# A two-block transformer kernel: router matmuls in column halves, routing on the chosen group's 8 logits, decay parameters computed among the experts

## The diff under test

The router's matmuls come in pairs. Even feature tiles write rows 0 to 63 of the sum and odd ones rows 64 to 127, with weights padded from 36 to 64 columns; a matmul with the 0/1 matrix `fold` adds the two halves and turns them in one step. The pairs run ahead of `out` tiles 3, 5 and 7, and the last one behind all tiles, with the first `turn_h` ahead of it. The turned logits come right behind the row sums, and the other `turn_h` behind them. ScalarE's part of `turn_h` is a step of its own (`rows_h`), behind its share of `row_sums`. In `route`, the chosen group's 8 logits are summed out of the 32, and the two maxima and their one-hot vectors are found on 8 columns instead of 32. `M` is spread back to 32 columns ahead of `rank`, the two one-hot matrices behind it. `place` is done in fewer VectorE operations: the count is read in place, constants are folded, and both rows are found with one multiply and one reduction. The computation of `lam` moves: ScalarE's two operations into `route`, VectorE's 21 to the end of the first pair of experts.

```diff
@@ -181,21 +182,20 @@
     step("evict", "r", 3)
     step("silu", 3, 4)
     step("mix", 3)
-    step("lam")
     for n in range(KD):
-        if n > 1:
-            step("router", n - 2)
+        if n > 1 and n % 2:
+            step("router", n // 2 - 1)
         tile("out", n)
         step("square", 1, n)
-    step("router", KD - 2)
-    step("router", KD - 1)
+    job("turn_h", 0, 0)
+    step("router", KD // 2 - 1)
     job("row_sums")
-    job("turn_h", 0, 0)
-    job("turn_h", 0, 1)
     job("turn_logits")
-    for t in range(1, TT):
+    for t in range(TT):
         for half in range(2):
-            job("turn_h", t, half)
+            if (t, half) != (0, 0):
+                job("turn_h", t, half)
+            step("rows_h", t, half)
     for n in range(3):
         job("ple", n)
@@ -432,7 +432,7 @@
-        w_router = view(slot[3], 0, KD, 36)
+        w_router = view(slot[3], 0, KD, 64)
...
-        wk32b = view(slot[3], 1296, TT, 32)
-        oh = [view(slot[3], 1424 + 128 * k, TT, 32) for k in range(2)]
+        ranked = view(slot[3], 1296, TT, 32)
+        oh = view(slot[3], 1424, 2, TT, 32)
...
-        cnt, nb, dd = (view(slot[3], 2192 + 32 * i, 32) for i in range(3))
+        w8, w8b, both8, *oh8 = (view(slot[3], 1968 + 32 * i, TT, 8) for i in range(5))
+        nb, dd = (view(slot[3], 2224 + 32 * i, 32) for i in range(2))
@@ -1194,13 +1195,16 @@
                         pe.wait_ge(diag_done, 2 * pr + hh + 1)
                         end(nc.tensor.matmul(o, C("ones"), osq[:, hh, :], start=True, stop=True))
                 elif kind == "router":
-                    k = arg[0]
-                    if k == 0:
+                    pair = arg[0]
+                    if pair == 0:
                         pe.wait_ge(mem_std, 1)
                         pe.wait_ge(ld["router"], 16)
-                    pe.wait_ge(xg_ready, k + 1)
-                    ins = nc.tensor.matmul(ps_[0:36, 7, :], w_router[:, k, :], hT[:, k, :], start=(k == 0), stop=(k == KD - 1))
-                    if k == KD - 1:
+                    pe.wait_ge(xg_ready, 2 * pair + 2)
+                    for side in range(2):
+                        k = 2 * pair + side
+                        ins = nc.tensor.matmul(ps_[64 * side:64 * side + 64, 7, :], w_router[:, k, :], hT[:, k, :], start=(pair == 0),
+                                               stop=(k >= KD - 2))
+                    if pair == KD // 2 - 1:
                         ins.then_inc(routed, 1)
                 elif kind == "row_sums":
                     o = begin(st)
@@ -1212,11 +1216,12 @@
                     o = begin(st)
                     pe.wait_ge(logits_done, 1)
                     for t in range(TT):
-                        ins = nc.tensor.transpose(o[:, t * 36:(t + 1) * 36], logits[0:36, t * P:(t + 1) * P], C("ident")[0:36, 0:36])
+                        ins = nc.tensor.matmul(o[:, t * 36:(t + 1) * 36], logits[:, t * P:(t + 1) * P], C("fold"), start=True, stop=True)
                     end(ins)
                 elif kind == "turn_h":
                     t, half = arg
                     o = begin(st)
+                    pe.wait_ge(xg_ready, 4 * half + 4)
                     for j in range(4):
                         ins = nc.tensor.transpose(o[:, j * P:(j + 1) * P], hT[:, 4 * half + j, t * P:(t + 1) * P], C("ident"))
                     end(ins)
@@ -1609,9 +1614,6 @@
                 elif kind == "mem_sum":
                     act.wait_ge(mem_sum, 1)
                     root(mem_rstd, ps_[:, 7, 0:NM], D).then_inc(mem_std, 1)
-                elif kind == "lam":
-                    link(fn(lw[0], prm[:, GAINS["lru_lambda_2"][0]:GAINS["lru_lambda_2"][1]], ACT.Abs))
-                    fn(lw[1], lw[0], ACT.Exp, scale=-1.0).then_inc(lam_exp, 1)
                 elif kind == "evict":
                     name, n = arg
                     if arg in NORMED:
@@ -1812,22 +1814,23 @@
                         nc.scalar.preload_act_table_set("sqrt_and_others")
                         fn(before_b, C("before"), ACT.Copy)
                         fn(ones_b, C("ones"), ACT.Copy)
-                    if arg[0] == KD - 1:
+                    if arg[0] == KD // 2 - 1:
                         act.wait_ge(routed, 1)
-                        fn(logits[0:36, :], ps_[0:36, 7, :], ACT.Copy).then_inc(logits_done, 1)
+                        fn(logits, ps_[:, 7, :], ACT.Copy).then_inc(logits_done, 1)
                 elif kind == "row_sums":
                     finished(act, st)
                     ins = frees(root(row_rstd, bank(st)[:, 0:TT], D), st)
                     taken(act, st)
                     act.sem_inc(std_done, 1)
-                elif kind == "turn_h":
+                elif kind == "rows_h":
                     t, half = arg
-                    finished(act, st)
+                    job = ("turn_h", t, half)
+                    finished(act, job)
                     cols = slice(half * 512, half * 512 + 512)
                     if (t, half) == (0, 0):
                         act.wait_ge(row_ready, 1)
-                    fn(htok_high[:, t, cols], bank(st), ACT.Copy, scale=row_rstd[:, t:t + 1])
-                    frees(fn(htok[:, t, cols], bank(st), ACT.Copy, scale=row_rstd[:, t:t + 1]), st)
+                    fn(htok_high[:, t, cols], bank(job), ACT.Copy, scale=row_rstd[:, t:t + 1])
+                    frees(fn(htok[:, t, cols], bank(job), ACT.Copy, scale=row_rstd[:, t:t + 1]), job)
                 elif kind == "ple":
                     finished(act, st)
                     frees(fn(ple_out[arg[0]], bank(st), ACT.Copy), st)
@@ -1836,6 +1839,8 @@
                     fn(w4e, w4, ACT.Exp).then_inc(r_exp, 1)
                     act.wait_ge(r_e2in, 1)
                     fn(col[5], col[4], ACT.Exp).then_inc(r_e2, 1)
+                    link(fn(lw[0], prm[:, GAINS["lru_lambda_2"][0]:GAINS["lru_lambda_2"][1]], ACT.Abs))
+                    fn(lw[1], lw[0], ACT.Exp, scale=-1.0).then_inc(lam_exp, 1)
                 elif kind == "moe":
                     def rows_in(m, q):
 
@@ -2044,22 +2049,6 @@
                 elif kind == "mem_sum":
                     dve.wait_ge(mem_std, 1)
                     link(v.reciprocal(mem_rstd, mem_rstd))
-                elif kind == "lam":
-                    dve.wait_ge(lam_exp, 1)
-                    link(v.tensor_scalar(lw[2], lw[1], 2.0, None, ALU.add))
-                    link(v.reciprocal(lw[2], lw[2]))
-                    link(v.tensor_tensor(lw[3], lw[1], lw[2], ALU.mult))
-                    link(v.tensor_tensor(lw[4], lw[3], lw[3], ALU.mult))
-                    link(v.tensor_scalar(lw[5], lw[4], 1.0 / 17, 1.0 / 15, ALU.mult, ALU.add))
-                    for d in (13, 11, 9, 7, 5, 3, 1):
-                        link(v.tensor_tensor(lw[5], lw[5], lw[4], ALU.mult))
-                        link(v.tensor_scalar(lw[5], lw[5], 1.0 / d, None, ALU.add))
-                    link(v.scalar_tensor_tensor(out=lw[5], in0=lw[5], scalar=2.0, in1=lw[3], op0=ALU.mult, op1=ALU.mult))
-                    link(v.tensor_scalar(lw[0], lam, -1.0, 0.0, ALU.mult, ALU.max))
-                    link(v.tensor_tensor(lw[5], lw[5], lw[0], ALU.add))
-                    v.tensor_scalar(nsp8, lw[5], -8.0, None, ALU.mult)
-                    v.tensor_scalar(nsp16, lw[5], -16.0, None, ALU.mult)
-                    v.tensor_scalar(sp8, lw[5], 8.0, None, ALU.mult).then_inc(lam_done, 1)
@@ -2317,46 +2306,47 @@
                     link(v.tensor_scalar(w4c, w4, 0.0, None, ALU.is_ge))
                     pick_first(w4b, w4c, rows(C("first4")), w4c, col[2])
 
-                    link(v.tensor_scalar(w4b, w4b, -1.0, BIG, ALU.add, ALU.mult))
-                    link(v.tensor_tensor(wk32.rearrange("p t (g e) -> p t g e", g=4),
-                                         lg[:, :, 4:36].rearrange("p t (g e) -> p t g e", g=4),
-                                         w4b.unsqueeze(3).to_broadcast([P, TT, 4, 8]), ALU.add))
-
+                    by_group = w4b.unsqueeze(3).to_broadcast([P, TT, 4, 8])
+
+                    def grouped(x):
+
+                        return x.rearrange("p t (g e) -> p t g e", g=4)
+
+                    def spread(x):
+
+                        return x.unsqueeze(2).to_broadcast([P, TT, 4, 8])
+
+                    link(v.tensor_tensor(grouped(wk32), grouped(lg[:, :, 4:36]), by_group, ALU.mult))
+                    link(v.tensor_reduce(w8, wk32.rearrange("p t (g e) -> p t e g", g=4), AX, ALU.add))
                     for k in range(2):
-                        link(v.tensor_reduce(col[2 + k], wk32, AX, ALU.max))
-                        link(v.tensor_tensor(wk32b, wk32, each(col[2 + k], 32), ALU.is_ge))
-                        pick_first(oh[k], wk32b, rows(C("first32")), wk32b, col[6])
+                        link(v.tensor_reduce(col[2 + k], w8, AX, ALU.max))
+                        link(v.tensor_tensor(w8b, w8, each(col[2 + k], 8), ALU.is_ge))
```

(67 more changed lines are left out.)

## The computation

```python
def rmsnorm_2(x, g):
    x32 = x.astype(jnp.float32)
    y = x32 * lax.rsqrt(jnp.mean(x32 * x32, axis=-1, keepdims=True) + NORM_EPS)
    return (y * g.astype(jnp.float32)).astype(x.dtype)

def hierarchical_moe(h, w_rg, b_rg, w_re, b_re, w_gate, w_up, w_down):
    ...
    xt = h.reshape(t_tok, d)                                        # 512 tokens x 1024
    lg = jnp.einsum('td,dg->tg', xt, w_rg).astype(f32) + b_rg.astype(f32)          # 4 groups
    g_sel = jnp.argmax(lg, axis=-1)
    p_group = jnp.take_along_axis(jax.nn.softmax(lg, axis=-1), g_sel[:, None], axis=-1)
    le = jnp.einsum('td,gde->tge', xt, w_re).astype(f32) + b_re.astype(f32)        # 4 x 8 experts
    le = jnp.take_along_axis(le, g_sel[:, None, None], axis=1)[:, 0]
    le_top, e_loc = lax.top_k(le, MOE_TOPK)                         # top 2
    gates = p_group * jax.nn.softmax(le_top, axis=-1)
    expert = (g_sel[:, None] * EXPERTS_PER_GROUP + e_loc).astype(jnp.int32)
    ...  # rows are sorted by expert into blocks; each expert is a SwiGLU MLP; results are added by weight

# first block, its end
    x = x + jnp.einsum('bse,ed->bsd', mix, w_out[l])
    x = x + hierarchical_moe(rmsnorm(x, ffn_norm_g[l]), ...)
# second block, inside rg_lru, the only user of the decay parameters
    log_a = -LRU_C * r * jax.nn.softplus(-lam.astype(jnp.float32))
```

## The kernel as it stood

| | |
|---|---|
| time, median of 3 runs | 1732.8 us (1732.21 to 1733.33) |
| profiled execution, its own time | 1731.78 us |
| span of the profiled execution | 1729.8 us |
| mean granted TensorE clock | 0.996 of full speed |
| TensorE busy (PE) | 1691.6 us, 98% of the span |
| VectorE busy (DVE) | 695.9 us, 40% |
| ScalarE busy (ACT) | 604.4 us, 35% |
| GpSimd busy (POOL) | 580.1 us, 34% |
| share of the chain that ended last | PE 89%, DVE 6%, ACT 2%, issue 1%, POOL 1% |

### Its profile

The page is one execution under the profiler, slowest core; times in us unless marked ns, Lnnn a source line. Parts: engine busy times, 40 slices in busy tenths (PEclk is TensorE's granted clock), DMA queues, the critical chain, the costliest instruction groups (busy, mean ns, idle before and its releaser), DMA issues.

```text
span 1729.8 us, 19935 instructions
## 1 busy us (share of the span) xinstructions
PE 1691.6 (98%) x8092; PEld 1172.6 (68%) x8092; DVE 695.9 (40%) x1119; ACT 604.4 (35%) x779; POOL 580.1 (34%) x280
## 2 busy tenths in 40 slices
PE   8999999999999999999999999999999999999998
PEld 5777765344434443437788877777788888888885
DVE  6766535333343333348651023333344421212145
ACT  5665435111000100024751255554333432323233
POOL 2331234122112202014334435554454443434342
PEclk9999999999999999999999999999999999999998
DMA  5221265899999999973212111112242222222301
GB/s 215 74 74 50 78 242 195 369 420 421 421 421 422 421 421 420 422 314 122 78 69 98 49 49 49 49 49 98 90 154 98 97 98 97 98 97 98 124 23 49
DMA packets 79068, 312.74 MB, mean 181 GB/s; under 512 B 3168, under 2 KB 6656, under 8 KB 54272
## 3 DMA queue, kind: packets, MB, share of 16 engines
q1 hardware_dynamic: 78416, 309.85, 46.0%
q0 software_dynamic: 272, 1.05, 0.2%
q10 hardware_dynamic: 288, 0.52, 0.1%
HBM read 307.22 MB, written 4.19 MB: 180 GB/s over the span
## 4 chain that ended last, share of the span: by engine, by line
PE 89%; DVE 6%; ACT 2%; issue 1%; POOL 1%; DMA 0%; POOLq 0%; SPq 0%; DVEq 0%; ACTq 0%
PE ps L928 44%; PE ps L1313 13%; PE ps L980 7%; PE ps L1337 7%; PE ps L1266 4%; PE ps L926 3%; PE ps L1463 2%; PE ps L1282 2%; PE ps L1283 1%; PE ps L1448 1%; PE ps L1506 1%; PE ps L1430 1%; DVE sb_xT L2406 1%; DVE sb_h_low L2124 1%; ACT sb_slot L1556 1%
## 5 line engine op out<-in xcount | busy, mean ns | idle before, releaser
L851 POOL TENSOR_TENSOR sb_w_parts<-sb_slot,sb_w_parts 128x2048 fp32r<-128x2048 f32 x59 | 274.8, 4659 | 379.1 <-ACT sb_w_parts L1556 379.1
L928 PE MATMUL ps<-sb_h_high,sb_w_parts 128*128 128x512 f32 x1120 | 268.3, 392 | 0.0
L928 PEld LDWEIGHTS ps<-sb_h_high,sb_w_parts 128*128 128x128 f32 x1120 | 210.1, 188 | 47.0 <-issue 3.1
L1556 ACT ACTIVATE sb_w_parts<-sb_slot 128x2048 fp32r<-128x2048 f32 x59 | 112.8, 1913 | 195.7 <-PE ps L928 186.8
L1313 PE MATMUL ps<-sb_slot,sb_hT 128*64 128x512 f32 x768 | 171.1, 594 | 0.0
L928 PE MATMUL ps<-sb_hidden_high,sb_w_parts 128*128 128x512 f32 x704 | 165.0, 389 | 0.0
L928 PEld LDWEIGHTS ps<-sb_hidden_high,sb_w_parts 128*128 128x128 f32 x704 | 132.1, 188 | 27.5
L815 POOL TENSOR_TENSOR sb_tile_parts<-sb_slot,sb_tile_parts 128x1024 fp32r<-128x1024 f32 x32 | 78.5, 2456 | 180.6 <-ACT sb_tile_parts L1556 180.6
L928 PE MATMUL ps<-sb_h_low,sb_w_parts 128*128 128x512 f32 x560 | 138.0, 389 | 0.0
L1313 PEld LDWEIGHTS ps<-sb_slot,sb_hT 128*64 128x64 f32 x768 | 53.5, 137 | 106.2 <-issue 106.2
L837 POOL TENSOR_SCALAR sb_chosen<-sb_cst,sb_small 128x256 fp32r<-128x256 f32 x28 | 25.3, 921 | 293.5 <-PE ps L1266 293.5
(11 more groups left out here) (344 smaller groups left out, 2682.3 us busy)
## 6 DMA issues: line engine op xcount, KB each, us to landing
sb_slot<-w_up SPq DMA_DIRECT2D x24, 2048.0 KB, 14.7
sb_slot<-w_gate SPq DMA_DIRECT2D x24, 2048.0 KB, 14.6
sb_slot<-w_down SPq DMA_DIRECT2D x21, 2048.0 KB, 15.3
sb_slot<-w_in SPq DMA_DIRECT2D x14, 2048.0 KB, 7.9
sb_R<-w_down SPq DMA_DIRECT2D x11, 2048.0 KB, 15.2
sb_slot<-tiles SPq DMA_DIRECT2D x32, 512.0 KB, 3.4
sb_R<-w_gate SPq DMA_DIRECT2D x8, 2048.0 KB, 14.3
sb_R<-w_up SPq DMA_DIRECT2D x8, 2048.0 KB, 15.1
```

The costliest lines, as they stand in the source:

```text
L851: nc.gpsimd.tensor_tensor(low, raw_part(g), high.bitcast(F32), ALU.subtract).then_inc(w_low, 1)
L928: ins = nc.tensor.matmul(o, w[:, k, at:at + P], h[:, k, :], start=first, stop=last)
L1556: return nc.scalar.activation(dst, src, f, **kw)
```

## Forecast, written ahead of the run

TensorE was taken to bound the kernel nearly everywhere, except from the last `out` tiles to the first gather, where other engines' chains do. Moving the gather 5.9 us earlier gave 1732.8 - 5.9 = 1726.9 us, range 1724.9 to 1729.3.

## Timing with the edit

The edit saved 0.53% of the run time.

| | before | after |
|---|---|---|
| time, median of 6 runs each | 1732.28 us (1731.81 to 1733.33) | 1723.19 us (1721.5 to 1725.07) |
| ratio, 95% interval | | 0.9947 (0.9936 to 0.9958) |
| profiled execution, its own time | 1731.78 us | 1724.52 us |
| its span | 1729.8 us | 1722.7 us |
| mean granted clock of timed runs | 0.9967 and 0.9966 (17 and 12 runs beside the experiments) | 0.9955 (6 runs) |

What follows compares the result with a forecast made beforehand.

Steps and rivals of the forecast that it cites:

- The decay parameters held up the first `out` tiles: First `out` tiles: without `lam` ahead, ScalarE waits only for the first tile; the low part comes about 2.4 us earlier.
- The router in column halves: Router ahead of the last `out` tile's end: a pair costs about 0.98 us, five products become three, saving 2.0 us.
- TensorE's own queue becomes the limit behind the row sums: Row sums at 266.0 to gather: TensorE work lasts to 285.4, evictions perhaps 0.3; gather moves from 291.63 to about 285.7.
- The VectorE chain itself: Routing: early turned logits save 0.8 us, 8-column chains and merged operations about 2.5 more; `chosen` ready near 284.5.
- The sum was taken over the changed stretch alone: Whole kernel: only the gather's 5.9 us gain counts and should reach the end, 1732.8 - 5.9 = 1726.9 us.
- the forecast named for a slower kernel: Router halves don't overlap, weights arrive no earlier, decay operations delay experts' output: 1734.5 us; chance 0.02 for over 0.2% slower.

## Looking back

### Why the prediction was right in direction and wrong in size

The changed kernel took 1723.19 us; the forecast was 1726.9 us, within 1724.9 to 1729.3. The main cause of the measured outcome is that the serial chains ahead of the first experts got shorter: by the traces the experts' first matmuls start 8.09 us earlier (294.88 instead of 302.97 us), of which 7.0 come from the moved and shortened work and 1.1 from where tiles lie in memory. The step that failed is the sum: it took it that nothing outside the changed chains gets faster, and tiles that moved in memory brought about 2.5 us in all. Step by step:

- **The decay parameters held up the first `out` tiles: right.** The forecast was 2.4 us. With the two ScalarE and 25 VectorE operations (the forecast counted 21) put back alone, ScalarE's split of the next weights came 2.54 us later. In their new place they cost nothing seen: they ran from 312.5 to 317.3 us in a gap of VectorE, which had its next work at 320.6.

- **The router in column halves: right, 2.0 us forecast, 2.2 measured.** From the second part of the third `out` tile to the row sums the kernel before took 40.67 us (229.76 to 270.43) and the changed one at the old layout 38.50 (228.44 to 266.94). A pair of feature tiles takes 1.01 us; with both summed into one half it takes 1.86 us and the experts start 3.36 us later. The trace agrees with the Trainium skill, "TensorE: Matmul & The Clock Gate", part 3 ("Packing small matmuls — row/col tiling"), by which matmuls with few weight columns run at the same time once their outputs start in different column groups. The 0.2 us missed fit the switches between router and tile matmuls, which are fewer: two tiles in a row take 11.40 us at the old layout, where a single one took 5.79. The kernel with both products in one half measured 1725.83 us.

- **TensorE's own queue becomes the limit behind the row sums: right, but its length was mis-sized.** The forecast gave this part 1.5 us, of 21.2 us ahead of the gather 19.7 should be left (its terms add up to 19.6). The chain after has 19.2 us (264.58 to 283.78), and the gather itself is 0.25 us shorter as it follows without a gap: 2.24 us in all up to the experts. With the old 32-column chains put back, 1.83 us of it were lost again and VectorE released the gather. The terms that were too long are the transposes (3.09 us, not 3.3), the products either side of the count (5.15 and 8.68 us, not 5.3 and 8.8), the count (0.34, not 0.5) and the 0.3 us set aside for evictions; the turned logits were too short (0.92 us, not 0.4), since the matmul that adds the halves is recorded as eight instructions, not four. The VectorE chain itself ended 18.3 us behind the start of the row sums instead of 20.9, so 2.6 us were saved where the forecast named 3.3; as TensorE was the limit, that changed nothing.

- **The sum was taken over the changed stretch alone: this step failed.** The forecast took it that all else runs as before, only earlier. But 68 more columns of constants moved every tile behind them by 272 bytes, and some 1,400 matmuls between a tile ahead of them and one behind became 2 to 4 ns shorter each (397 to 394 ns, 395 to 391 or 392 ns). In the traces that is 1.1 us ahead of the experts (0.6 of it before the change even begins) and 1.4 us in the second block. The kernel before with 68 unused columns, which has the same instructions, gains 1.1 and 1.2 us in the same two places; the changed kernel with the new constants in a tile of their own, so that all else lies as before, loses 1.2 and 1.45 us there. The medians put it at 0.9 us in the first pair (1731.2 against 1732.12 us) and 4.3 us in the second (1728.66 against 1724.37), on either side of the traces' 2.3 to 2.7; falls of the clock differ from run to run by as much. The busy time of these matmuls is 5.4 us less in all, so about half of it reached the end. Where the other half went was not followed up.

- **The clock and the start vary from run to run: not forecast.** One fall, to 1.2 GHz, costs up to 1.7 us: 32 matmuls behind a gap took 8.78 us in one profile of the changed kernel and 7.09 us in another. At 160 us, where TensorE had little to do, a fall cost 0.3 us. One profile of the changed kernel ran 1.2 us behind the other from the start, as its first input landed later. So 7.0 us of shorter chains and 2.5 of layout make 9.5 us, and 9.1 were measured; the 0.4 between them is within what falls, the start and the end move. The mean granted clock of the changed kernel was lower (0.9955 and 0.9950 in its two sets of runs, 0.9967 and 0.9966 before), but the half-clock end counts in it: in the profiles it was 8.9 us long before, 11.8 and 10.9 us after, and 2.9 us more of it lower the mean by 0.0008, but cost only 0.6 us.

Of the 3.7 us between forecast and time, 0.5 lie in the time of the kernel before (1732.8 us in the three runs at hand, 1732.28 in six), 1.1 in the sizes of the shortened chains and 2.5 in the layout, less the 0.4. Nothing that the forecast named for a slower kernel came: the halves ran side by side, the weights came earlier, and the moved decay operations held up nothing.

With the layout held as before, the change took 4.1 us off the median (1728.66 against 1732.77 us) at a mean clock of 0.9949, and 6.8 us in the one run at 0.998, beside two of the kernel before at 0.998. The second figure agrees with the 7.0 us of the traces, but is a single run. The forecast of 5.9 us for the moved work was thus 1.1 us short, and with the old layout the time lies inside the range; the range, 4.4 us wide, had no room for the layout besides.

Open is why the mean clock is lower. The unused columns alone brought the mean to 0.9948, the changed work at the old layout to 0.9949, so either will do it. The Trainium skill, "TensorE: Matmul & The Clock Gate", part 1 ("The HAM clock gate"), says that the point at which the clock rises varies from run to run, as it depends on the phase at the kernel's start. Here it is the falls that vary: the same gap ahead of the first experts' output was followed by a fall in one of two profiles of the changed kernel. Whether shifts of a microsecond or less put such gaps in a worse place was not tried.

### What to carry to other kernels

Ask of each edit what it does to the addresses of tiles, not only to the instructions: an added table of constants can move the duration of every matmul whose two operands lie on either side of it, either way, and with thousands of matmuls 3 ns each are worth as much as an optimization. Not all of what the matmuls save reaches the end: 2.5 of 5.4 us here. A control with the new layout and the old code, or the other way round, costs one run. Where a serial chain of small operations runs beside a fixed queue of another engine, shorten it only until that queue is the limit, then count the queue link by link. And with gains of a few microseconds, set two traces side by side instruction by instruction and look at the granted clock of each stretch: the mean clock of a run also counts the end, where the clock costs little, and a median moves with where the falls happen to lie.

### What was not expected of the hardware

- Matmuls of the same shape and types took 397 ns at one distance between weights and data in memory and 394 ns at one 272 bytes larger, with the old code and with the new; those whose operands moved together stayed at 392 ns. Another pair of tiles of which only one moved (128x256) went from 300 to 304 ns.
- A gap of about 2.4 us in TensorE's work (308.79 to 311.16 us after, 317.00 to 319.24 before) was followed by the clock's fall in some executions and not in others. A fall cost 1.7 us there and 0.3 us at 160 us, where TensorE had little to do. The six runs of the changed kernel spread over 3.6 us (1721.5 to 1725.07).
- In `route`, with 32 columns instead of 128, VectorE's reductions and comparisons went from 0.29 and 0.52 us to 0.19, the multiply with constants and the masking only from 0.43 us to 0.33 to 0.35, while GpSimd was busy beside them in both kernels.
